# Output product of the S5 and mLSTM groups in three split passes, native pairs moved ahead of them

### What is the reference?

```python
y = jnp.concatenate([retention_mixer(p_ret, ...), s5_mixer(p_s5, ...),
                     hyena_mixer(p_hy, ...), mlstm_mixer(p_ml, ...)], axis=-1)   # (1, 256, 1024) float32
mix = y @ w_out[l]                                                              # (1024, 1024) float32
h = layer_norm(DN_ALPHA * h + mix, ln1_w[l], ln1_b[l])
f = swiglu(h, ...) if l % 2 == 0 else moe_swiglu(h, ...)
h = layer_norm(DN_ALPHA * h + f, ln2_w[l], ln2_b[l])
```

### What does the change do?

The pairs of the S5 and mLSTM groups go in three split passes, in both layers (32 of the 64 products of a run). ScalarE copies the four weight blocks of each column half and the groups' rows into fp32r (the high parts), and VectorE subtracts to make the low parts. For mLSTM the scaling of the transposed rows writes the high part, and VectorE makes the low part from PSUM. The order of the pairs on TensorE changes, and VectorE's subtractions for the first unit of the next stage move ahead of `mixed_norm`'s place into the mixer. The counters of three reused semaphores start at offsets (left out below).

```diff
+        ow_hi = [[over_sb(f"ow_hi{hf}{g}", a, g * 1024, [P, 2, 512]) for g in range(2)]
+                 for hf, a in enumerate(("hT", "spec"))]
+        ow_lo = [over_sb(f"ow_lo{hf}", "ring0", MIX * (1 + hf), [P, KT, 512]) for hf in range(2)]
+        oy_hi = [over_sb("oy_hi_s5", "uT", 0, [P, 2, L]), over_sb("oy_hi_ml", "cv", 2048, [P, 2, L])]
+        oy_lo = over_sb("oy_lo", "yT", 0, [P, KT, L])
...
 # the queue of loads
             sp.wait_ge(n_ev, 2)
+            sp.wait_ge(y_split, OLO)
             sp.wait_ge(z_out, 2)
...
             def out_product(l, group, b):
-                if group in ("ret", "mlstm"):
-                    pe.wait_ge(n_ev, 2 * l + (1 if group == "ret" else 2))
+                in_parts = group in ("s5", "mlstm")
+                if group == "ret":
+                    pe.wait_ge(n_ev, 2 * l + 1)
                 elif group == "hyena":
                     pe.wait_ge(z_out, 2 * l + 2)
                 else:
-                    pe.wait_ge(b_out, l + 1)
+                    pe.wait_ge(y_split, OLO * l + (5 if group == "s5" else 6))
                 t, hf = b // 2, b % 2
...
                 for i, k in enumerate(GROUPS[group]):
+                    if in_parts:
+                        g = group == "mlstm"
+                        y_parts = oy_hi[g][:, i, t * P:(t + 1) * P], oy_lo[:, k, t * P:(t + 1) * P]
+                        w_parts = ow_hi[hf][g][:, i, :], ow_lo[hf][:, k, :]
+                        for m, (a, c) in enumerate(SPLIT):
+                            ins = mm(bank[b][:, :], y_parts[a], w_parts[c], start=(n == 0 and i == 0 and m == 0),
+                                     stop=(n == 3 and i == 1 and m == 2))
+                        continue
                     ins = mm(bank[b][:, :], yT[:, k, t * P:(t + 1) * P], w[:, k, :],
...
 # TensorE, mix_0
                 ml_out(0, 3)
+                out_product(0, "hyena", 1)
+                out_product(0, "ret", 1)
                 out_product(0, "s5", 0)
                 out_product(0, "s5", 2)
-                out_product(0, "hyena", 1)
-                out_product(0, "ret", 1)
                 out_product(0, "s5", 1)
                 out_product(0, "hyena", 0)
+                out_product(0, "ret", 0)
                 head_out(1, 4)
                 out_product(0, "s5", 3)
                 out_product(0, "mlstm", 3)
                 out_product(0, "mlstm", 2)
-                out_product(0, "ret", 0)
                 out_product(0, "mlstm", 0)
...
 # TensorE, mix_1
                 ml_scores(1, 0)
-                out_product(1, "s5", 3)
                 out_product(1, "ret", 3)
+                out_product(1, "hyena", 2)
                 ml_out(1, 0)
                 ml_out(1, 1)
                 ml_scores(1, 1)
                 out_product(1, "ret", 2)
                 ml_out(1, 2)
                 ml_out(1, 3)
-                out_product(1, "s5", 2)
                 out_product(1, "hyena", 0)
                 out_product(1, "ret", 0)
+                out_product(1, "s5", 2)
                 out_product(1, "ret", 1)
                 out_product(1, "s5", 1)
-                out_product(1, "hyena", 2)
+                out_product(1, "s5", 3)
+                out_product(1, "hyena", 1)
                 head_out(3, 4)
-                out_product(1, "hyena", 1)
+                out_product(1, "s5", 0)
                 out_product(1, "mlstm", 3)
                 out_product(1, "mlstm", 2)
-                out_product(1, "s5", 0)
                 out_product(1, "mlstm", 0)
...
                 ins.then_inc(n_ev, 1)
+            def out_weights_hi(l, hf):
+
+                s, v = win_use(l, 6 + hf)
+                ac.wait_ge(win_in[s], v)
+                if hf == 0:
+                    ac.wait_ge(pj, 12 * (l + 1))
+                else:
+                    ac.wait_ge(z_pr, 2 * l + 2)
+                w = win[s][:, :].rearrange("p (k n) -> p k n", k=KT)
+                for g, k in enumerate((2, 6)):
+                    act(ow_hi[hf][g][:, :, :], w[:, k:k + 2, :], ACT.Copy).then_inc(ow_hi_ready, 1)
+
+            def s5_out_hi(l):
+
+                ac.wait_ge(b_out, l + 1)
+                act(oy_hi[0][:, :, :], yT[:, 2:4, :], ACT.Copy).then_inc(ow_hi_ready, 1)
+
+            def ml_out_hi(l):
+
+                ac.wait_ge(n_tr, 2 * l + 2)
+                for c, done in enumerate((ow_hi_ready, n_ev)):
+                    act(oy_hi[1][:, c, :], bank[4][:, c * L:(c + 1) * L], ACT.Copy, scale=W("ml_gn")[:, c:c + 1]
+                        ).then_inc(done, 1)
+
             def ret_qk(l):
...
 # ScalarE, mix_0
                 hyena(0, 0)
+                out_weights_hi(0, 0)
                 ret_qk(0)
...
                 ml_floor(0)
+                out_weights_hi(0, 1)
                 s5_gelu(0)
...
                 ml_exps(0, 3)
+                s5_out_hi(0)
                 first_ff_hi(0)
                 first_ff_hi(1)
-                head_out(1, 4, W("ml_gn"), 6)
+                ml_out_hi(0)
             def vg_weights_hi(half):
...
 # ScalarE, mix_1
                 hyena(1, 1)
+                out_weights_hi(1, 0)
                 ret_qk(1)
                 silu_qk(1, 4)
                 silu_qk(1, 5)
                 s5_gelu(1)
+                out_weights_hi(1, 1)
                 s5_gate(1)
...
                 ml_exps(1, 3)
+                s5_out_hi(1)
                 first_up_hi(0)
                 first_up_hi(1)
-                head_out(3, 4, W("ml_gn"), 6)
+                ml_out_hi(1)
             def first_ff_hi(w):
...
                 ve.wait_ge(b_x, 2 * (v + 1))
+
+            def out_weights_lo(l, n):
+
+                hf, g = n // 2, n % 2
+                ve.wait_ge(ow_hi_ready, OHI * l + n + 1)
+                w = win[win_use(l, 6 + hf)[0]][:, :].rearrange("p (k n) -> p k n", k=KT)
+                k = slice(2 + 4 * g, 4 + 4 * g)
+                tt(ow_lo[hf][:, k, :], w[:, k, :], ow_hi[hf][g][:, :, :].bitcast(F32), ALU.subtract
+                   ).then_inc(ow_split, 1)
+
+            def s5_out_lo(l):
+
+                ve.wait_ge(ow_hi_ready, OHI * l + 5)
+                tt(oy_lo[:, 2:4, :], yT[:, 2:4, :], oy_hi[0][:, :, :].bitcast(F32), ALU.subtract).then_inc(y_split, 1)
+
+            def ml_out_lo(l):
+
+                ve.wait_ge(n_ev, 2 * l + 2)
+                for c in range(2):
+                    ins = stt(out=oy_lo[:, 6 + c, :], in0=bank[4][:, c * L:(c + 1) * L],
+                              scalar=W("ml_gn")[:, c:c + 1], in1=oy_hi[1][:, c, :].bitcast(F32),
+                              op0=ALU.mult, op1=ALU.subtract)
+                ins.then_inc(y_split, 1)
             def s5_skip(l):
...
 # VectorE, mix_0
                 s5_tile_rotate(0, 7)
+                out_weights_lo(0, 0)
+                out_weights_lo(0, 1)
                 ret_decay(0, 0)
...
                 ml_mask(0, 1)
+                out_weights_lo(0, 2)
+                out_weights_lo(0, 3)
                 ml_mask(0, 2)
                 ml_weights(0, 0)
                 ml_weights(0, 1)
                 ml_mask(0, 3)
                 ml_weights(0, 2)
                 ml_weights(0, 3)
+                s5_out_lo(0)
                 ml_norm(0)
+                ff_up_lo(0, 0)
                 head_scale(1)
+                ff_up_lo(0, 1)
+                ml_out_lo(0)
             def mix_1():
...
 # VectorE, mix_1
                 s5_skip(1)
+                out_weights_lo(1, 0)
                 ret_decay(1, 2)
                 ret_decay(1, 3)
+                out_weights_lo(1, 1)
                 ret_norm(1)
                 hyena_gate(1, 1)
                 head_scale(2)
                 s5_end(1)
                 ml_mask(1, 0)
                 ml_mask(1, 1)
+                out_weights_lo(1, 2)
                 ml_weights(1, 0)
                 ml_weights(1, 1)
                 ml_mask(1, 2)
                 ml_mask(1, 3)
+                out_weights_lo(1, 3)
                 ml_weights(1, 2)
                 ml_weights(1, 3)
+                s5_out_lo(1)
                 ml_norm(1)
+                first_up_lo(0)
                 head_scale(3)
+                first_up_lo(1)
+                ml_out_lo(1)
+                up_lo(0, 1, MOE_SLOTS[0])
+
+            def first_up_lo(part):
+
+                ve.wait_ge(e_uh, 1)
+                rows_ = slice(2 * part, 2 * part + 2)
+                hi = ex_up_hi[:, rows_, :].rearrange("p k n -> p (k n)")
+                cols, s = slice(part * UPW // 4, (part + 1) * UPW // 4), MOE_SLOTS[0]
+                ins = tt(ring_lo[s][:, cols], ring[s][:, cols], hi.bitcast(F32), ALU.subtract)
+                if part:
+                    ins.then_inc(e_ul, 1)
             def up_lo(g, q, s):
...
 # VectorE, ahead of mixed_norm
                     mix_1()
-                for w in range(2):
-                    if l == 0:
-                        ff_up_lo(0, w)
-                    else:
-                        up_lo(0, w, MOE_SLOTS[0])
```

(13 more changed lines are left out.)

### What did one profiled run look like?

How to read it: one execution, slowest core, us unless ns; L and a number is a source line. 1 busy time by engine, 2 the same in 40 slices (tenths; PEclk the granted TensorE clock), 3 DMA queues, 4 the chain that set the end, 5 groups by cost and what they waited for, 6 DMA issues and landing times.

```text
span 1547.8 us, 17636 instructions
## 1 busy us (share of the span) xinstructions
PE 1514.1 (98%) x7046; PEld 1192.3 (77%) x7046; DVE 1340.9 (87%) x1428; ACT 977.1 (63%) x1011; POOL 94.5 (6%) x55
## 2 busy tenths in 40 slices
PE   7999999999999999999999999999999999999997
PEld 5666578878767667888888888888888888888885
DVE  8998678887899768888898899888888988889887
ACT  6232465655312537777777777777777777777775
POOL 0111000000021110000100100100100100100100
PEclk9999999999999999999999999999999999999999
DMA  8322645653442469999999999999999999999991
GB/s 346 138 80 82 236 164 204 254 212 119 191 163 82 180 254 373 373 376 373 385 377 370 387 372 383 377 386 371 377 382 373 377 383 392 381 401 365 397 363 45
DMA packets 45081, 458.35 MB, mean 296 GB/s; under 512 B 4792, under 2 KB 5048, under 8 KB 11840
## 3 DMA queue, kind: packets, MB, share of 16 engines
q1 hardware_dynamic: 39504, 438.78, 71.8%
q0 software_dynamic: 3264, 12.06, 2.8%
q10 hardware_dynamic: 2224, 6.31, 1.1%
HBM read 444.01 MB, written 13.12 MB: 295 GB/s over the span
## 4 chain that ended last, share of the span: by engine, by line
PE 90%; DVE 7%; ACT 2%; issue 1%; DMA 0%; SPq 0%; DVEq 0%
PE bank L1279 39%; PE bank L1308 20%; PE bank L1130 5%; PE bank L1142 4%; PE bank L950 4%; PE bank L724 3%; PE bank L745 3%; PE bank L1132 3%; PE bank L1287 2%; PE bank L694 1%; PE bank L742 1%; PE bank L877 1%; PE bank L896 1%; PE bank L766 0%; DMA lnb<-ln 0%
## 5 line engine op out<-in xcount | busy, mean ns | idle before, releaser
L2415 DVE TENSOR_TENSOR ring_lo<-ring,ex_up_hi 128x2048 fp32r<-128x2048 f32 x224 | 513.1, 2291 | 63.0 <-ACT ex_up_hi L1682 62.5
L1682 ACT ACTIVATE ex_up_hi<-ring 128x2048 fp32r<-128x2048 f32 x224 | 429.2, 1916 | 105.6 <-PE bank L1279 105.6
L1279 PE MATMUL bank<-ex_up_hi,ex_x_hi 128*128 128x512 f32 x896 | 361.4, 403 | 2.5 <-DVE ring_lo L2415 1.6
L1279 PE MATMUL bank<-ring_lo,ex_x_hi 128*128 128x512 f32 x896 | 350.6, 391 | 0.0
L1279 PE MATMUL bank<-ex_up_hi,ex_x_lo 128*128 128x512 f32 x896 | 349.5, 390 | 0.0
L2593 DVE TENSOR_TENSOR ring_lo<-ring,ex_w_hi 128x2048 fp32r<-128x2048 f32 x111 | 253.2, 2281 | 0.0
L1831 ACT ACTIVATE ex_w_hi<-ring 128x2048 fp32r<-128x2048 f32 x111 | 211.7, 1907 | 0.0
L1279 PEld LDWEIGHTS bank<-ring_lo,ex_x_hi 128*128 128x128 f32 x896 | 168.2, 188 | 36.3
L1279 PEld LDWEIGHTS bank<-ex_up_hi,ex_x_hi 128*128 128x128 f32 x896 | 168.4, 188 | 34.6 <-DVE ring_lo L2415 2.7
L1279 PEld LDWEIGHTS bank<-ex_up_hi,ex_x_lo 128*128 128x128 f32 x896 | 168.8, 188 | 31.0
L1308 PE MATMUL bank<-ex_w_hi,ex_mid_hi 128*128 128x512 f32 x448 | 174.6, 390 | 0.0
(11 more groups left out here) (386 smaller groups left out, 1905.0 us busy)
## 6 DMA issues: line engine op xcount, KB each, us to landing
ring<-moe SPq DMA_DIRECT2D x112, 2048.0 KB, 8.5
ring<-moe SPq DMA_DIRECT2D x112, 1024.0 KB, 8.6
ring<-ffn SPq DMA_DIRECT2D x11, 3072.0 KB, 10.6
win<-w_in SPq DMA_DIRECT2D x12, 2048.0 KB, 12.0
win<-w_out SPq DMA_DIRECT2D x4, 2048.0 KB, 7.8
lnb<-ln SPq DMA_DIRECT2D x4, 1024.0 KB, 5.9
tab<-yT ACTq DMA_DIRECT2D x8, 512.0 KB, 5.4
ring<-tab SPq DMA_DIRECT2D x1, 3072.0 KB, 10.3
```

Of the source, the lines that this page charges most:

```text
L1279: ins = mm(b[:, :], ex_x[x % 3][x_][:, k, :], (ex_up_hi, lo)[w_][:, k, :], start=(k == 0 and m == 0), stop=(k == KT - 1 and m == 2))
L1682: act(ex_up_hi[:, HS * q:HS * (q + 1), :], wt[:, HS * q:HS * (q + 1), :], ACT.Copy).then_inc(e_uh, 1)
L2415: tt(ring_lo[s][:, half], ring[s][:, half], hi.bitcast(F32), ALU.subtract).then_inc(e_ul, 1)
```

### What were the times without the change?

| | |
|---|---|
| median of 3 runs | 1549.6 us (1548.73 to 1549.67) |
| profiled execution, own time | 1549.62 us |
| its span in the profile | 1547.8 us |
| busy TensorE, VectorE, ScalarE | 1514.1 us (98%), 1340.9 us (87%), 977.1 us (63%) |
| granted TensorE clock, mean | 0.997 |
| output products in layer 0 | from 160.9 us to 195.9 us |
| output products in layer 1 | from 524.4 us to 560.8 us |

### What was predicted before the run?

TensorE was taken to bound both mixers' ends, so the change could give at most about 5.5 us. Sum: 2 x 0.8 - 0.4, about 1.2 us saved, giving 1548.3 us, range 1546.0 to 1550.3.

### What happened to the run time?

The edit hardly moved the run time (+0.34%).

The changed kernel takes 1554.18 us (median of 8 runs, 1553.85 to 1555.54) against 1549.53 us before (8 runs, 1548.73 to 1550.21): 4.65 us more, ratio 1.0034 with a 95% interval of 1.0024 to 1.0043 (the two medians alone give 1.0030). The span of the profiled execution went from 1547.8 to 1552.3 us, its mean granted TensorE clock from 0.997 to 0.994.

A forecast was written before the change was run, and what follows sets the result against it.

The forecast's parts named there:

- The step that failed: Layer 0, ahead of the retention decay: two weight subtractions eat into a 3.72 us gap, release score banks about 0.4 us later.
- priced each subtraction at 1.17 us: Weight parts on VectorE: four 128x1024 subtractions a layer at 1.17 us each, most falling into idle time.
- A split pair is 1.37 us, a native one 1.72.: Output pairs on TensorE: three split passes a product at 0.23 us each, against two native records of 0.43 us.
- Each layer keeps about 0.8 us.: End of each layer's mixer: of about 5.2 us hidden by native pairs, 4.4 remains, so 0.8 us is saved.
- TensorE's wait for the mLSTM low parts: After the head transposes: one split pair covers ScalarE copies, then VectorE subtractions; TensorE waits about 0.5 us.
- from bank 2's last product to the norm's transposes: Mixer end: the second tile's norm takes 4.13 us plus some 0.3 us for handovers, which two split pairs don't hide.
- bank 2 was done: Pair for bank 2 ends about where it did; only the two pairs behind it get shorter, 2.74 us against three native's 5.16.
- The rival.: Low parts hold VectorE up on both serial chains, about 1.5 us a layer, 1551.5 us; chance of slower 0.07.

### Why was the prediction wrong?

The prediction was 1548.3 us, 1.2 us faster; the kernel came out 4.65 us slower, outside the range. The main cause is the place of two subtractions: VectorE makes the first low parts of layer 0's weights right ahead of the first two retention decays, the multiplications that take the scores out of two PSUM banks (the score banks), and TensorE waits for those. The step that failed is the one that priced them: it let them use up an idle gap of 3.72 us of VectorE, release the score banks a little later, and cost about 0.4 us. That stretch of layer 0 grew by 6.8 us. With the two subtractions moved behind the first two decays, and nothing else changed, the kernel took 1548.27 us, a little under the 1549.13 us of the kernel before that ran beside it.

The cost has three layers, told apart by runs:

- **Their own length.** The gap of 3.72 us lay behind the first two decays, not ahead of them. VectorE had no idle time where the subtractions were put, and TensorE needs those decays before it can write the next scores. With GpSimd held back so that both subtractions took 2.4 us, TensorE waited 0.8 us, and the kernel took 1549.26 us: 1.0 us more than with the two behind the decays.
- **GpSimd.** The prediction priced each subtraction at 1.17 us from a row beside which GpSimd was idle. Here GpSimd's state sum of 128x1024 became ready at the same moment. The first subtraction took 1.23 us, the sum 3.39 us instead of 2.36, the second subtraction 3.38 us: one after the other. So the subtractions took 4.5 us together and TensorE waited 3.0 us. With TensorE kept busy during that wait the kernel took 1551.25 us, 2.0 us more than with GpSimd held back. The profile before held the warning, in layer 1: a VectorE operation on two SBUF operands took 1.56 us beside such a sum, and 0.69 us without. The Trainium skill, page "SBUF — State Buffer", section "SBUF: two separate sides", says that a VectorE instruction with two SBUF inputs and a GpSimd instruction that reads SBUF take turns: the one that starts first holds the ports that they share, and the other is fully blocked. The runs agree (3.38 us for the second subtraction, and 1.2 us each with the sum held back). The same page's section "Who interferes with whom" says that DMA never contends with a compute engine, and here too the subtractions kept their 2.4 us with a load at 276 GB/s beside them.
- **The clock.** Behind the wait of 3.0 us TensorE's granted clock fell from 1.00 to 0.50 (from 2.4 to 1.2 GHz), from 148.4 to 158.7 us, while it worked without a gap. That is the largest layer: filling the wait with 13 products that nobody reads gave 2.9 us back (1554.18 to 1551.25 us), and in the profile 3.7 us. The prediction had no term for it. The Trainium skill, page "TensorE: Matmul & The Clock Gate", section "What's actually happening", says that the low clock is the default and activity releases it; the trace agrees, with the fall behind the wait and the return during the unbroken work that followed it.

By the medians these layers add up to 1.0 + 2.0 + 2.9 = 5.9 us, and the kernel with the two subtractions behind the decays is 0.9 us below before: 5.0 us, against 4.65 measured (the before that ran beside the changed kernel was 0.4 us slower). The runs of one kernel spread by up to 4 us, so the single sizes are better read in the profiles. From layer 0's first score pair to the retention head transposes pass 19.2 us in the kernel before and with the two behind the decays, 20.1 with GpSimd held back, 22.3 with TensorE kept busy and 26.0 in the changed kernel: 0.9, 2.2 and 3.7 us, 6.8 in all.

The lines of the profile before in layer 1 that showed the turns, VectorE's and then GpSimd's:

```profile
505.30 1.56 DVE L2076 TENSOR_TENSOR lnb<-lnb 128x512 f32<-128x512 f32 x1
...
508.35 0.69 DVE L2076 TENSOR_TENSOR lnb<-lnb 128x512 f32<-128x512 f32 x1
...
503.96 2.35 POOL L568 TENSOR_TENSOR ring<-ring 128x1024 f32<-128x1024 f32 x1 [15.92 <-DVE ring L2257]
```

The other steps:

- **A split pair is 1.37 us, a native one 1.72.** Three split pairs in a row took 4.13 us. With native products and all the side work kept the kernel was 4.7 us slower than the changed one. 1.7 us of that lie in each layer's end, so the passes themselves save time; another 1.7 us of its profile is a lower clock at the start of layer 1.
- **Each layer keeps about 0.8 us.** Layer 0's end became 0.2 us shorter, layer 1's 0.9. TensorE's wait for the mLSTM low parts was 0.4 us, as said (0.5), and from bank 2's last product to the norm's transposes passed 4.3 us (4.4 said). But in both layers bank 2 was done 0.4 us later than before, where the prediction had it about where it was: the two pairs behind the wait, 12 passes, took 3.04 us instead of 2.74. That leaves 0.2 us a layer. The other 0.7 us of layer 1 is luck, by a path that the prediction did not have: three products that nobody reads stand there between the pairs and the transposes in both kernels. They took 0.67 us of the chain before, and lie inside TensorE's wait for the norm now.
- **The rival.** That the low parts hold VectorE up at the late decay was the prediction's own way to the slower side, at 1.5 us a layer. The place was right for layer 0, the price was not: it left out GpSimd and the clock.

Those three products (six records of L619) in layer 1's chain of waits of before:

```profile
550.52 10.30 PE bank L950 x24
560.83 0.67 PE bank L619 x6
561.49 0.45 PE bank L647 x4
```

In that of after the norm's scaling on VectorE (L1962) leads to the transposes (L658) instead:

```profile
564.62 1.29 DVE h L1962
...
565.96 0.67 PE bank L658 x4
```

### What carries over to other kernels?

Side work goes behind the instruction that releases another engine, not ahead of it; an engine's idle time counts only on the side of that instruction where it lies. Before a duration is borrowed from another stage, see what GpSimd does at the same moment if the instruction reads two SBUF tensors. A wait of TensorE is priced with the clock that may follow it: here 3.0 us of waiting cost as much again at half clock, while behind a wait of 0.8 us the clock stayed at 1.00.

### What did the runs show of the hardware?

The clock also falls in work that no kernel here changed, in some executions and not in others. At the start of layer 1 TensorE waits 1.9 us for ScalarE in all of them and is busy 2.1 to 2.5 of 4 us. In the profile with GpSimd's sum held back the granted clock was 0.50 two microseconds later, in that with the two subtractions behind the decays it stayed at 1.00, after the same 2.12 of 4 us. The table of windows of the first:

```profile
400.00:404.00 4.00, 2.12 (x18) 1.86 (x17) 1.80 (x3) 3.97 (x9) 0.00 (x0) 1.00 1.03 438
...
406.00:408.00 2.00, 2.00 (x6) 1.59 (x5) 0.00 (x0) 1.44 (x1) 0.00 (x0) 0.50 1.02 434
```

And of the second:

```profile
399.00:403.00 4.00, 2.12 (x18) 1.68 (x16) 2.18 (x3) 3.60 (x8) 0.00 (x0) 1.00 1.03 439
...
405.00:407.00 2.00, 2.00 (x11) 1.75 (x11) 0.00 (x0) 0.97 (x1) 0.00 (x0) 1.00 0.96 410
```

It is worth some 1.7 us in this kernel (the first 24 records of layer 1 took 7.1 us in the kernel with native products and 5.5 before), more than the 1.2 us that the change was forecast to save. What decides between the two outcomes was not tried.
